# Up-projections: two more half chunks split between the norm's steps, no modulation chunks in the first pair

## What was changed

In each up-projection the first pair has no modulation unit any more; the unit goes to the pair after the last that had one. The fifth and sixth half chunks are split inside the norm: on ScalarE after steps 4 and 6, on VectorE after steps 5 and 7. The pair loops therefore start at chunk 3 in the first pair, the runs of equal pairs are cut anew, and the work of the second block's last gate row moves from the fifth pair to the sixth.

```diff
--- before.py
+++ after.py
@@ -112,11 +112,11 @@
 STREAM = (
     ("in1", (0, 1, 0, 1, 0), True),
     ("out1", (1, 1), False),
-    ("up1", (1,) * 8 + (0,) * 3, False),
+    ("up1", (0,) + (1,) * 8 + (0,) * 2, False),
     ("down1", 5, False),
     ("in2", (1, 0, 0, 0, 0, 0), True),
     ("out2", (1, 1), False),
-    ("up2", (1,) * 4 + (0,) * 7, False),
+    ("up2", (0,) + (1,) * 4 + (0,) * 6, False),
     ("down2", 0, False),
 )
 
@@ -325,10 +325,10 @@
         RUNS = {
             "in1": [(0, 1, "W"), (1, 2, "T"), (2, 3, "T"), (3, 4, "W"), (4, 5, "T")],
             "out1": [(0, 1, "T"), (1, 2, "T")],
-            "up1": [(0, 1, "M"), (1, 8, "M"), (8, 9, "M"), (9, 11, "M")],
+            "up1": [(0, 1, "M"), (1, 2, "M"), (2, 9, "M"), (9, 10, "M"), (10, 11, "M")],
             "in2": [(0, 1, "W"), (1, 2, "T"), (2, 3, "T"), (3, 4, "W"), (4, 5, "W"), (5, 6, "W")],
             "out2": [(0, 1, "T"), (1, 2, "T")],
-            "up2": [(0, 1, "M"), (1, 4, "M"), (4, 5, "M"), (5, 11, "M")],
+            "up2": [(0, 1, "M"), (1, 2, "M"), (2, 5, "M"), (5, 6, "M"), (6, 11, "M")],
         }
 
         K_ORDER = {name: (0, 1, 2, 3) for name in RUNS}
@@ -631,7 +631,7 @@
                         ended = (ph, 0, i0, i, r) if blk else (ph, 1, i0 - 1, i - 1, r)
                         for half in range(2):
                             h = 2 * (c % 4) + half
-                            if i0 > 0 or c >= 2:
+                            if i0 > 0 or c >= 3:
                                 round_half(pair.m0 + c, half, r, raw_stride(pair))
                             if i0 == 0 and blk == 0:
                                 continue
@@ -814,7 +814,7 @@
             pairs("out1", epi_none, between=block_sums)
             lead("up1", range(2))
             residual_sums(3)
-            norm(1, "up1", {1: 2, 3: 3})
+            norm(1, "up1", {1: 2, 3: 3, 4: 4, 6: 5})
             up("up1", 0)
             down("down1", 0, "up1")
 
@@ -922,10 +922,10 @@
             act.wait_ge(epi_done, blocks_before("up2"))
             nc.scalar.activation(y[:, 1, D // 2:], y[:, 1, D // 2:], ACT.Copy, scale=sm(P_RSTD + 1)).then_inc(sem("y_scaled"), 1)
             norm_sums(3)
-            norm(3, "up2", {1: 2, 3: 3})
+            norm(3, "up2", {1: 2, 3: 3, 4: 4, 6: 5})
 
             def last_row(at):
-                if at == 35:
+                if at == 43:
                     gate_row(1)
 
             up("up2", 1, last_row)
@@ -1292,7 +1292,7 @@
             lead("up1", range(2))
             last_epi("out1", epi_residual)
             norm_sums(1)
-            norm(1, "up1", {2: 2, 4: 3}, colA(A_FFN, KT))
+            norm(1, "up1", {2: 2, 4: 3, 5: 4, 7: 5}, colA(A_FFN, KT))
             up("up1", 0)
             down("down1", 0, "up1")
 
@@ -1524,10 +1524,10 @@
                                        op0=ALU.mult, op1=ALU.add).then_inc(sem("x_new"), 1)
             norm_sums(3)
             scales(SCALE_F, colA(A_FPRE, KT), 64)
-            norm(3, "up2", {2: 2, 4: 3}, sm(SCALE_F, KT), modc[:, 48:64])
+            norm(3, "up2", {2: 2, 4: 3, 5: 4, 7: 5}, sm(SCALE_F, KT), modc[:, 48:64])
 
             def last_row(at):
-                if at == 33:
+                if at == 41:
                     gate_diag(colB(B_FPOST, KT), 80)
 
             up("up2", 1, last_row)
@@ -1994,10 +1994,10 @@
             def last_row(at):
                 if at == 0:
                     norm(3, range(4, 8))
-                if at == 34:
-                    pe.wait_ge(sem("up_summed"), 30)
+                if at == 42:
+                    pe.wait_ge(sem("up_summed"), 32)
                     gate_row(1)
-                if at == 35:
+                if at == 43:
                     pe.wait_ge(sem("row_ready"), 2)
 
             pairs("up2", between=last_row, summed=22)
```

## The program it belongs to

```python
def conv_ffn(h, w_up, conv_w, conv_b, w_down):        # first block
    up = h @ w_up                                     # (256, 2048) @ (2048, 11264)
    c = conv_b + ...                                  # causal convolution of width 3 along the tokens
    gate, val = jnp.split(c, 2, axis=-1)
    return (jax.nn.silu(gate) * val) @ w_down         # (256, 5632) @ (5632, 2048)

# first block:  x = x + conv_ffn(rmsnorm(x, ffn_norm_g), ...)
# second block: mod = silu(c) @ w_mod + b_mod         # (2048,) @ (2048, 12288), split in six: sh_m, sc_m, g_m, sh_f, sc_f, g_f
#               h = rmsnorm_2(x, ffn_pre_w) * (1 + sc_f) + sh_f
#               x = x + g_f * rmsnorm_2(conv_ffn_2(h, ...), ffn_post_w)
```

## Where the time went without the edit

| | |
|---|---|
| time, median of 3 runs | 2300.75 us (2296.65 to 2300.95) |
| the profiled execution | 2302.44 us, span 2300.6 us |
| TensorE (PE) busy | 2242.6 us, 97% of the span |
| VectorE (DVE) busy | 1616.2 us, 70% |
| ScalarE (ACT) busy | 1165.2 us, 51% |
| the chain that ended last | PE 94%, DVE 4%, ACT 1% |
| granted TensorE clock, mean | 0.991 |

### One profiled run, no edit

One profiled execution on the slowest core, in us unless ns is written; L12 is line 12 of the kernel. 1 busy time (PEld: TensorE's weight loads), 2 busy tenths in 40 slices (PEclk: granted clock), 3 DMA queues, 4 the chain that ended last, 5 costly groups with the idle time before them and its releaser, 6 DMA issues.

```text
span 2300.6 us, 32837 instructions
## 1 busy us (share of the span) xinstructions
PE 2242.6 (97%) x12468; PEld 1951.3 (85%) x12468; DVE 1616.2 (70%) x1868; ACT 1165.2 (51%) x1381; POOL 76.2 (3%) x49
## 2 busy tenths in 40 slices
PE   7999998999999999999899999979999999999998
PEld 7879887888888888888888999768888888888886
DVE  5579677788888667677745766778886666665555
ACT  5454544556555554444535445545555554544444
POOL 0005200000000000000000110000000000000000
PEclk9999999999999999999999999989999999999999
DMA  8657375887878566778465454657885555555553
GB/s 306 221 167 254 128 262 217 290 291 278 289 278 285 189 198 235 295 281 314 165 235 183 148 165 156 240 199 258 290 289 186 183 185 189 189 182 198 187 199 111
DMA packets 190430, 512.84 MB, mean 223 GB/s; under 512 B 12201, under 2 KB 14201, under 8 KB 166409
## 3 DMA queue, kind: packets, MB, share of 16 engines
q1 hardware_dynamic: 190169, 511.51, 63.9%
q10 hardware_dynamic: 176, 0.14, 0.0%
HBM read 509.52 MB, written 2.10 MB: 222 GB/s over the span
## 4 chain that ended last, share of the span: by engine, by line
PE 94%; DVE 4%; ACT 1%; DMA 0%; issue 0%; POOL 0%; DVEq 0%; SPq 0%; ACTq 0%
PE ps L1659 28%; PE ps L1618 16%; PE ps L1620 16%; PE ps L1619 16%; PE ps L1661 14%; DVE w_lo L963 1%; DVE region L1064 1%; PE ps L1757 1%; PE ps L1924 1%; ACT w_hi L498 0%; DVE a_hl L1054 0%; DMA x<-in_x 0%; DVE region L1199 0%; PE ps L1979 0%; ACT region L572 0%
## 5 line engine op out<-in xcount | busy, mean ns | idle before, releaser
L963 DVE TENSOR_TENSOR w_lo<-raw,w_hi 128x1024 fp32r<-128x1024 f32 x768 | 953.7, 1250 | 619.2 <-ACT w_hi L498 617.9
L498 ACT ACTIVATE w_hi<-raw 128x1024 fp32r<-128x1024 f32 x768 | 809.5, 1058 | 909.2 <-PE ps L1620 513.0
L1659 PE MATMUL ps<-a_hl,w_hi 128*128 128x512 f32 x2816 | 987.8, 395 | 8.9 <-DVE w_lo L963 8.7
L1661 PE MATMUL ps<-a_hl,w_lo 128*128 128x256 f32 x2816 | 791.1, 281 | 0.0
L1659 PEld LDWEIGHTS ps<-a_hl,w_hi 128*128 128x128 f32 x2816 | 529.8, 188 | 131.8 <-DVE w_lo L963 9.4
L1661 PEld LDWEIGHTS ps<-a_hl,w_lo 128*128 128x128 f32 x2816 | 534.4, 190 | 0.2 <-issue 0.2
L1618 PE MATMUL ps<-w_hi,a_hl 128*128 128x512 f32 x1280 | 501.0, 391 | 2.2 <-DVE a_hl L1077 2.2
L1619 PE MATMUL ps<-w_lo,a_hl 128*128 128x512 f32 x1280 | 498.2, 389 | 0.0
L1620 PE MATMUL ps<-w_hi,a_hl 128*128 128x512 f32 x1280 | 498.2, 389 | 0.0
L1618 PEld LDWEIGHTS ps<-w_hi,a_hl 128*128 128x128 f32 x1280 | 240.3, 188 | 54.6 <-issue 4.8
L1620 PEld LDWEIGHTS ps<-w_hi,a_hl 128*128 128x128 f32 x1280 | 240.3, 188 | 50.0
(11 more groups left out here) (188 smaller groups left out, 865.0 us busy)
## 6 DMA issues: line engine op xcount, KB each, us to landing
raw<-in_w_up SPq DMA_DIRECT2D x176, 1024.0 KB, 5.0
raw<-in_w_mod SPq DMA_DIRECT2D x96, 1024.0 KB, 5.0
raw<-in_w_in SPq DMA_DIRECT2D x88, 1024.0 KB, 5.1
raw<-in_w_down SPq DMA_DIRECT2D x88, 1024.0 KB, 4.8
raw<-in_w_out SPq DMA_DIRECT2D x32, 1024.0 KB, 5.1
x<-in_x SPq DMA_DIRECT2D x2, 1024.0 KB, 6.7
out_x<-x SPq DMA_DIRECT2D x4, 512.0 KB, 2.7
c_row<-in_c SPq DMA_DIRECT2D x1, 1024.0 KB, 11.1
```

Source lines behind the costliest of these rows:

```text
L498: nc.scalar.activation(w_hi[:, hh % HL_SLOTS, :], raw[:, n % RAW_SLOTS, half * HALF:(half + 1) * HALF], ACT.Copy).then_inc(hi_ready, 1)
L963: v.tensor_tensor(w_lo[:, hh % HL_SLOTS, :], raw[:, n % RAW_SLOTS, half * HALF:(half + 1) * HALF], w_hi[:, hh % HL_SLOTS, :].bitcast(F32), ...
L1659: mmul(bank, w_hi[:, hh % HL_SLOTS, wc], a_hl[:, kt, :, :].rearrange("p l s -> p (l s)"), start=first and kk == 0, stop=False, skip_group_ ...
L1661: mm = mmul(bank[:, S:2 * S], w_lo[:, hh % HL_SLOTS, wc], a_hi[:, kt, :], start=False, stop=last and kk == len(kts) - 1, skip_group_check= ...
```

## Forecast, written ahead of the run

TensorE's chain was taken to set the end: 8.7 us of waiting plus about 3.6 us of low clock, less some tenths, saves about 11.7 us, giving 2289 us (2285 to 2294); faster 0.9, same 0.08, slower 0.02.

## Timing with the edit

The edit hardly moved the run time (-0.46%).

| | before | after |
|---|---|---|
| time, median of 20 runs | 2300.64 us (2295.21 to 2316.44) | 2292.91 us (2283.53 to 2301.31) |
| ratio | | 0.9954, 95% interval 0.9938 to 0.9971 |
| the profiled execution | 2302.44 us, span 2300.6 us | 2297.32 us, span 2295.5 us |
| granted TensorE clock, mean | 0.991 | 0.993 |
| PE / DVE / ACT busy | 2242.6 / 1616.2 / 1165.2 us | 2245.7 / 1616.0 / 1141.2 us |

The kernel is faster: by 7.7 us from median to median, by about 10.6 us by the ratio (0.0046 x 2300.64). The two profiled executions differ by only 5.1 us, and PE is busy for 3.1 us longer after the change than before it. Both call for an explanation.

What follows compares the result with a forecast made beforehand.

Steps and rivals of the forecast that it cites:

- TensorE is starved by VectorE's queue, and it lies on the path that sets the end: Start of both up-projections: TensorE waits 8.7 us for low halves while VectorE works off a modulation chunk first; on TensorE's chain.
- The sixth half chunk is ready when TensorE ends the fifth, or some tenths late: Start of the up-projections: sixth half ready near 397, TensorE ending the fifth at 397.5; some tenths deducted for lateness.
- The feared end: Norm before the up-projections: two added subtractions delay it, TensorE waits as long, clock still falls; about 2300 us, same 0.08.
- The moved modulation chunks cost nothing in a later pair: Later up-projection pair carrying the chunks: TensorE busy 40.00 of 40 us, VectorE 34.03, so they cost nothing there.
- The sum: Both up-projection starts: 8.7 us waiting plus about 3.6 us low clock, less some tenths for a late sixth half: about 11.7 us.

## Afterwards

### Why the prediction was right, and where its sum was too simple

**The main cause** of the gain is that TensorE no longer stands still at the start of the two up-projections. Before, it waited there for low halves of weights for 8.7 us in two stretches (4.1 and 4.6 us), because VectorE, when the norm was done, first worked off a modulation chunk of 2.28 us and only then subtracted the half chunk that was due; after the change no wait for low halves is left there but a pause of about 0.15 us. With the wait went the low clock behind it: the granted clock over the two starts was 0.93 (25.9 us) and 0.94 (30 us) and is 1.00 in both, some 3.6 us. Between executions in which TensorE works at one pace, the first up-projection took 6.0 us less (490.3 and 490.2 us against 496.7 and 495.9), and the whole kernel, by an estimate, about 12 us less.

- *TensorE is starved by VectorE's queue, and it lies on the path that sets the end.* Right. With only the fifth and sixth half chunk split inside the norm, the wait came back in front of the seventh, behind two modulation chunks (6.0 us, clock still 0.93 and 0.94), and the kernel took 1.0008 of the time before (0.9993 to 1.0024). With only the modulation chunks moved, 5.0 us of waiting stayed, the clock did not fall, and the kernel took 0.9975 (0.9954 to 0.9995). Only both together gave 0.9954 (0.9938 to 0.9971).
- *The sixth half chunk is ready when TensorE ends the fifth, or some tenths late.* Right in the first up-projection: VectorE ends its subtraction at 395.8 (394.60 + 1.22), and TensorE takes it up at 396.37 without a gap. In the second it was 0.15 us late (TensorE started at 1554.85 in one execution, due at 1554.70). The lateness itself is small, but in two of the four executions TensorE ran slower from that pause on (0.353 instead of about 0.347 us for a pair of matmuls) up to the gate row, eight matmuls of another job, or past it; that effect the prediction did not have.
- *The feared end, that the two added subtractions delay the norm so far that TensorE waits as long,* did not come: their 2.4 us lie in VectorE's time while TensorE still has halves to work on, and PE is busy 25.90 of 25.90 us and 30.00 of 30.00 us over the two starts.
- *The moved modulation chunks cost nothing in a later pair.* Right: in the ninth pair of the first up-projection, to which the unit moved, VectorE is busy 32.32 of 40 us (740 to 780) where it was 26.83, and PE 40.00 both times.
- *The sum, 8.7 + 3.6 less some tenths, so about 11.7 us and 2289 us.* The terms were right in size: at one pace the change is worth about 12 us. What failed was a silent assumption under the step from the sum to the time, that TensorE's pace of 233 matmuls in 40 us, read from one execution, holds in every execution. An up-projection also runs at 228 in 40 us, at full granted clock and without a gap, and that costs 9.3 us (499.6 and 499.5 us for the first up-projection of the changed kernel against 490.3 and 490.2). Four executions of the unaltered kernel after had both up-projections slow (2303.82 us), the first and part of the second (2297.32 us), the second alone (2292.63 us), or half of the second (2288.20 us); the kernel before took 2302.44 us with part of the second slow and 2294.95 us with none. Less the slow pace they agree within 2.0 us for each kernel.

So the median fell by 7.7 us to 2292.91 us and not by 11.7, within the range that was given (2285 to 2294) but 3.9 us above the likeliest time. That it lies within is in part luck: 13 of the 20 runs do, and 12 further runs of the same kernel had a median of 2294.37 us, just outside. The scatter fits paces that differ by up to 19 us between executions; the fastest of 20 runs of each kernel are 11.7 us apart (2295.21 and 2283.53).

Whether the change also makes the slow pace likelier is open. Of sixteen starts of an up-projection (two in each of eight profiles), the six behind a wait that brought the clock down all ran on at the fast pace; of the ten others four did, and six ran slow up to the gate row or to the end. The means of all runs are 10.5 us apart in the first set (20 of each kernel) and 9.0 us in the second (29 before, 12 after), less than the 12 us at one pace. Both lean that way, but the starts are few, and the slowest run of the kernel before, 2316.44 us, is some 20 us above its time at the fast pace, so it too seems to run slow in both up-projections at times.

### What to carry to other kernels

When a matrix engine starves at the start of a stage, read what the feeding engine has in its program order between the last step of the stage before and the first tile that is due: work that nobody waits for belongs behind it, and tiles whose inputs are long there belong into the gaps in front. Do both and look at the clock: a wait costs its length and the slow matmuls behind it, and shortening it can save the second part at once. Before two profiles are compared for a change of half a per cent, count the matmuls in equal windows at full clock in each; where the counts differ, the difference of the spans is not the change's alone.

### What the runs showed that was not expected

- A stream of the same matmuls, without a gap and at a granted clock of 1.00, has two paces: 40/233 = 172 ns and 40/228 = 175 ns for one matmul on average. Every turn that was found lies at a break in the stream; between breaks no profile turned, over up to 1391 pairs of matmuls. In four of the eight profiles it turned at the gate row's eight matmuls, in both directions. In two of the changed kernel it turned at the pause of 0.15 us in front of the sixth half chunk of the second up-projection. With only the modulation chunks moved it turned at a wait of 2.7 us in the second. It also turned at the norm's sixteen transposes between the second and the third half chunk: in the kernel after, pairs of matmuls start 0.347 us apart before those at 386.14 and 0.353 us behind them. In other executions the same breaks left it as it was. What decides the draw at such a place was not found. The Trainium skill (TensorE: Matmul & The Clock Gate, section "Back-to-back issue gap") says that in a stream of weight loads and matmuls both set the spacing; the traces agree so far as weight loads fill 34.7 to 35.3 of each 40 us at either pace, and do not show which of the two makes the difference.
- The clock went to the lower level behind waits of 4.1 and 4.6 us and of 2.9 and 3.1 us (0.93 and 0.94 over the starts) and stayed at the upper one behind waits of 2.3 and 2.7 us (1.00 and 1.00).
